# A hybrid decoder step: SyncE issues all MoBA pages, GpSimd all selected-value pages

**Trace summary.** How to read it: one execution, slowest core, us unless ns; L and a number is a source line. 1 busy time by engine, 2 the same in 40 slices (tenths; PEclk the granted TensorE clock), 3 DMA queues, 4 the chain that set the end, 5 groups by cost and what they waited for, 6 DMA issues and landing times.

```text
span 770.0 us, 17310 instructions
## 1 busy us (share of the span) xinstructions
PE 734.7 (95%) x6888; PEld 656.8 (85%) x6888; DVE 432.7 (56%) x746; ACT 286.1 (37%) x561; POOL 205.7 (27%) x281
## 2 busy tenths in 40 slices
PE   9999999988988799999999999999999999999994
PEld 8999989866564346589999999999999999999993
DVE  4878994655644442556866556433563355536366
ACT  5222334555553232533434454212341134323125
POOL 0000527012235783003747721001110012100433
PEclk9999999999999999999999999999999999999997
DMA  9656773387698998321432333322233322325002
GB/s 342 172 154 181 207 211 93 146 278 277 220 299 302 251 304 239 119 83 56 137 137 83 87 105 103 117 83 83 83 105 92 106 75 91 110 83 165 1 15 98
DMA packets 63979, 113.47 MB, mean 147 GB/s; under 512 B 17017, under 2 KB 36218, under 8 KB 63226
## 3 DMA queue, kind: packets, MB, share of 16 engines
q1 hardware_dynamic: 57370, 95.58, 40.6%
q0 software_dynamic: 6528, 16.78, 6.4%
HBM read 107.90 MB, written 6.52 MB: 149 GB/s over the span
## 4 chain that ended last, share of the span: by engine, by line
PE 78%; DVE 10%; issue 4%; ACT 3%; SPq 3%; DMA 2%; POOL 0%; ACTq 0%; DVEq 0%; POOLq 0%
PE psum L788 55%; PE psum L807 4%; PE psum L815 3%; PE psum L894 2%; DMA moba_hi<-in_moba_pages 2%; PE psum L928 2%; PE psum L1093 2%; PE psum L1081 1%; PE psum L863 1%; DVE yc L1681 1%; SPq L705 1%; DVE wL L1611 1%; PE psum L942 1%; SPq L627 1%; DMA moba_lo<-in_moba_pages 1%
## 5 line engine op out<-in xcount | busy, mean ns | idle before, releaser
L1611 DVE TENSOR_TENSOR wL<-raw,wH 128x1024 fp32r<-128x1024 f32 (+1 forms) x87 | 109.5, 1260 | 89.2 <-ACT wH L1246 89.2
L1246 ACT ACTIVATE wH<-raw 128x1024 fp32r<-128x1024 f32 (+1 forms) x87 | 88.8, 1021 | 101.6 <-PE psum L788 100.5
L788 PE MATMUL psum<-oxH,wH 128*128 128x260 f32 (+1 forms) x512 | 105.0, 286 | 0.7 <-DVE oxL L2035 0.5
L788 PE MATMUL psum<-oxH,wL 128*128 128x260 f32 (+1 forms) x512 | 103.9, 284 | 0.0
L788 PE MATMUL psum<-oxL,wH 128*128 128x260 f32 (+1 forms) x512 | 103.4, 283 | 0.0
L1575 POOL TENSOR_TENSOR hsq<-relu 128x520 f32<-128x520 f32 x32 | 33.8, 1056 | 217.9 <-ACT relu L1425 217.9
L788 PE MATMUL psum<-opH,wH 128*128 128x260 f32 x400 | 85.9, 296 | 3.6 <-DVE wL L1611 1.4
L788 PEld LDWEIGHTS psum<-oxH,wH 128*128 128x128 f32 x512 | 79.5, 189 | 2.5 <-issue 1.7
L788 PE MATMUL psum<-opH,wL 128*128 128x260 f32 x400 | 81.5, 286 | 0.0
L788 PE MATMUL psum<-opL,wH 128*128 128x260 f32 x400 | 81.0, 285 | 0.0
L788 PEld LDWEIGHTS psum<-oxL,wH 128*128 128x128 f32 x512 | 79.9, 190 | 0.0
(11 more groups left out here) (387 smaller groups left out, 1300.5 us busy)
## 6 DMA issues: line engine op xcount, KB each, us to landing
raw<-in_panels SPq DMA_DIRECT2D x88, 512.0 KB, 3.6
nsa_ring<-in_nsa_pages SPq DMA_DIRECT2D x128, 96.0 KB, 2.2
moba_hi<-in_moba_pages SPq DMA_DIRECT2D x36, 256.0 KB, 5.1
moba_lo<-in_moba_pages SPq DMA_DIRECT2D x36, 256.0 KB, 4.7
moba_hi<-in_moba_pages POOLq DMA_DIRECT2D x28, 256.0 KB, 5.7
moba_lo<-in_moba_pages POOLq DMA_DIRECT2D x28, 256.0 KB, 5.3
xres<-in_xT SPq DMA_DIRECT2D x8, 260.0 KB, 4.9
xres<-in_xT SPq DMA_DIRECT2D x1, 2080.0 KB, 9.6
```

The costliest lines, as they stand in the source:

```text
L788: last = mm(out[:, hf, 0:cols], w, x[:, k, hf * HALF:hf * HALF + cols], start=(t == 0 and j == 0), stop=(t == KT - 1 and j == 2))
L1246: fn(wtiles(0, n).rearrange("p a b -> p (a b)")[:, cols], raw[:, n % NRAW, cols], ACT.Copy).then_inc(h_done, 1)
L1611: tt(wtiles(1, n).rearrange("p a b -> p (a b)")[:, cols], raw[:, n % NRAW, cols], wtiles(0, n).rearrange("p a b -> p (a b)")[:, cols].bitc ...
```

**Old kernel.**

- time, median of 3 runs: 768.91 us (768.2 to 770.05)
- profiled execution: time, span: 771.64 us, 770.0 us
- PE (TensorE matmul) busy: 734.7 us, 95%
- DVE (VectorE) busy: 432.7 us, 56%
- ACT (ScalarE) busy: 286.1 us, 37%
- POOL (GpSimd) busy: 205.7 us, 27%
- chain that ended last: PE 78%, DVE 10%, issue 4%, ACT 3%, SyncE's queue 3%, DMA 2%
- DMA: 113.47 MB, mean 147 GB/s

**Task.**

```python
# selected branch of native sparse attention: 16 blocks of 64 rows, chosen per query
kg, vg = ks[bi, idx], vs[bi, idx]
sc = jnp.einsum('bqhd,bqjsd->bqhjs', q, kg) * ATTN_SCALE
p2 = masked_softmax(sc.reshape(b, c, h, k * l), mask.reshape(b, c, 1, k * l))
o_sel = jnp.einsum('bqhjs,bqjsd->bqhd', p2.reshape(sc.shape).astype(q.dtype), vg)
# MoBA: blocks of 256 keys, the top 3 past blocks plus the own one
_, top = lax.top_k(s, min(MOBA_TOPK, nb))
kg, vg = kp[bi, idx, :, hi], vp[bi, idx, :, hi]
o_moba = jnp.einsum('bqhjs,bqjsd->bqhd', p.reshape(sc.shape).astype(q.dtype), vg)
# mixer, then a feed-forward layer of width 4096
mix = jnp.concatenate([y_conv, o_nsa, o_moba, y_pool], axis=-1) @ lw['w_out']
x = layer_norm(ALPHA * x + mix, lw['ln1_g'], lw['ln1_b'])
ff = jnp.square(jax.nn.relu(x @ lw['w_up'])) @ lw['w_down']
```

**Change tried.** SyncE issues both units of a pair, eight pages in a row, at step `mp`; GpSimd's part of MoBA's pages and its two semaphores go. All sequences of the selected values go to GpSimd, whose first group waits for the page table and for the last input panel.

```diff
-SELV_POOL = (1, 3, 5, 6)
+SELV_POOL = tuple(range(B))
...
-        moba_odd = [sem(f"moba_odd_pages{i}") for i in range(2)]
...
                 elif kind == "mp" and 2 * n + 4 < MU:
-                    ids = pages(4 * (2 * n + 4), 4)
+                    ids = pages(4 * (2 * n + 4), 8)
                     sp_.wait_ge(mp_mm, n + 1)
-                    load_unit(2 * n + 4, ids)
+                    load_unit(2 * n + 4, ids[:4])
+                    load_unit(2 * n + 5, ids[4:])
...
-                        if e and n >= 2:
-                            pe.wait_ge(moba_odd[n % 2], 64 * (n // 2))
-                        else:
-                            pe.wait_ge(moba_in[u % 4], 64 * (u // 4 + 1))
+                        pe.wait_ge(moba_in[u % 4], 64 * (u // 4 + 1))
...
-                if kind == "mp" and 2 * n + 5 < MU:
+                if kind == "selv" and n // 4 in SELV_POOL:
+
                     if n == 0:
                         pool.wait_ge(ids_in, 16)
-                    q = 2 * n + 5
-                    ids = pool_pages(4 * q)
-                    pool.wait_ge(mp_mm, n + 1)
-                    for j, v in enumerate(ids):
-                        pool.dma_start(moba_ring[q % 4][:, j, :],
-                                       a["moba_pages"][bass.ds(v, 1)].rearrange("a p n -> (a p) n")).then_inc(moba_odd[q % 4 // 2], 16)
-                if kind == "selv" and n // 4 in SELV_POOL:
-
-                    if n == 4:
                         pool.wait_ge(mm_done, N_IN_PANELS)
                     pool.wait_ge(mp_mm, MB1 + n // SELV_T - 1)
                     for p, v in enumerate(pool_pages(n * 4), n * 4):
```

**Estimate beforehand.** GpSimd's issue of 128 value pages was to bound the kernel, making the eighth sequence's pages 13.5 us late for TensorE: 768.9 + 13.5 + 0.5 - 1 = about 782 us, 8 times in 10 between 776 and 788.

**Effect.** The edit cost 1.7% of the run time.

The changed kernel takes 783.35 us (median of 4 runs, 783.21 to 784.86) against 769.47 us before (4 runs): ratio 1.0171, 95% interval 1.0148 to 1.0194. Its profiled execution took 783.42 us with a span of 781.7 us. That of the kernel before took 771.64 us, 2.2 us above its median, so the two spans differ by 11.7 us while the medians differ by 13.9 us.

What follows compares the result with a forecast made beforehand.

Steps and rivals of the forecast that it cites:

- 32 groups x 2.69 us: GpSimd's issue of all 128 value pages, four per group: 86.1 us, beginning no earlier than the last input panel's end.
- Catching up behind the stall: Time regained after TensorE's stall for the late value pages: minus 1 us.
- Plus 0.5 us in the panels: In the input panels, eight pages in a row from SyncE end later than four beside four: plus 0.5 us.
- The landing of the last page: From issue of the last value page at about 318.9 us, 4.4 us to landing at about 323.3 us.
- The seventh product: TensorE's value product of the seventh sequence: its pages are there at 312.5 us, six late.
- What comes back on SyncE's side: SyncE no longer issues value pages ahead of MoBA pages: at most 5 us back, disappearing in the stall.
- The other side: GpSimd, freed of MoBA waits, issues a page in about 0.57 us; pages in time, about 765 us; faster 0.07.

**Why the prediction was right, and where its parts were off.**

**The cause.** The change makes GpSimd issue all 128 selected-value pages, and its issue time sets the end of the attention: the value product of the eighth sequence, a step of TensorE, waits for that sequence's last page. GpSimd issues four in 2.69 us, from 232.02 to 320.00 us; the last page lands at 321.51 us and the eighth value product, which had run at 309.75 us, runs at 321.55 us. The kernel takes 783.35 us instead of 769.47. With the pages of three of the eight sequences left out and nothing else altered, the kernel took 766.09 us, a ratio of 0.9944 (0.9918 to 0.997) to the kernel before, and the eighth product ran at 304.19 us. With the same bytes in 32 issues of four pages instead of 128 of one, no product waited for value pages, and the time was that of before (ratio 1.0013). So it is the time of the 128 issues, with the page numbers loaded for them, and not the bytes.

**Why the same work takes longer in other hands.** From the end of the panels on, 128 value pages and 48 MoBA pages (pairs 10 to 15) have to be issued. Before, each engine had 88 of them: GpSimd 88 / 4 x 2.69 = 59 us of issue, SyncE 53 us (41.2 us for its 64 value pages, 12.3 us for its 24 MoBA pages). The change makes it 128 for GpSimd, 86 us, and 48 for SyncE, 27 us (4.0 to 5.0 us for each eight). Before, the eighth product ran 77 us after the end of the panels. GpSimd's list is now longer than that, and SyncE's is the short one. The Trainium skill (Perfetto Trace Analysis, section DMA Optimizations) says that balancing transfers over the engines that can issue them may help where descriptor generation is the limit. These traces agree: with 59 against 53 us of issue the kernel was 13.9 us faster than with 86 against 27 us.

**The sum.** I took 32 groups x 2.69 us from the end of the last panel plus one landing, 90.5 us in all. The mark for that end is the MoBA value product that follows the last panel, at 230.63 us in the kernel after; from its start to the last landing it is 90.9 us. From there to the eighth product it took 77.0 us before and 90.9 us after: plus 14.0 before rounding, where I had 13.5 and where the medians of the times say 13.9. The predicted 782 us stands against 783.35. The mechanism came as forecast; that the sum is so close is in part luck, as terms below missed by up to 2.7 us and cancelled.

**Terms that were off.**
- Catching up behind the stall, put at minus 1 us from no row: there is none. From the eighth product to the output projection it is 22.13 us against 22.15.
- Plus 0.5 us in the panels for eight pages in a row, from no row either: not seen. The MoBA value product at the end of the panels came 2.2 us earlier in the trace after, but a kernel whose program up to there is that of before had it at 230.61 us too, so nothing there can be put down to the change.
- The landing of the last page: I took the median of 4.4 us, it was 2.04 us. The median of the trace before is of pages that landed while MoBA's 256 KB pages were also loaded; the last MoBA page of the kernel after was issued at about 292 us. What made up for it: the first page was issued 1.4 us after the mark (232.02 against 230.63 us), and with a few gaps the issue of the last page began 87.5 us behind that of the first, not within 86.1. The 2.4 us too much and the 2.7 us too little cancel by luck. The Trainium skill (DMA: Bandwidth & Descriptors, section Anatomy of one DMA) has for a transfer issued from GpSimd about 2.0 us and its bytes at 436 GB/s, an estimate of 2.08 us for 32 KB. The groups issued from 298 to 306 us had medians of 2.0 to 2.1 us, which agrees, but other pages took up to 7.1.
- The seventh product, put at 312.5 us: it ran at 315.11 us, 2.6 us later. Its last four pages landed in 7 us instead of 2, right after a transfer of 2080 KB had been issued. It did not move the end, as the eighth sequence's pages came later still, though only just: the eighth product waited 0.34 us for them.
- What comes back on SyncE's side, put at 5 us at most and lost in the stall: it was lost, and it was about 1.9 us. From the mark to the fifth value product it is 62.2 us against 64.1 before, with SyncE at the MoBA pages of pair 11 at 242.80 instead of 251.25 us, and 2.4 us of waits for MoBA pages instead of 6.6.
- The other side, in which GpSimd freed of MoBA's waits issues a page in 0.57 us: it did not happen. The 0.4 us ahead of each group of four stayed: 0.32 us of it are the loading of the next four page numbers, which the chain shows in GpSimd's own queue, and not a wait for MoBA.

**The clock.** In the stretch from 309 to 335 us the granted clock was 0.80 after and 1.00 before, around TensorE's waits. It shows in TensorE's work between them: 32 score products of MoBA took 1.94 us, where they took 1.08 before, and of the 15.8 us by which the way from the fifth to the eighth product grew, only 11.6 are waits. It costs nothing here: the eighth product still waits 0.34 us for its pages, so what stands before it would only have waited longer at full clock, and what comes behind takes as long as before.

**Each half alone is slower too, in another place.** With all MoBA pages on SyncE and the value pages divided as before, the kernel took 780.29 us (ratio 1.0122), with 12.0 us of waits (6.6 before) for MoBA pages that stood behind value pages in SyncE's list, and none for value pages. With all value pages on GpSimd and MoBA divided as before it took 809.5 us in one run. And with the whole change but 48 value pages given back to SyncE, 24 of them right ahead of the last pair's MoBA pages, it took 777.65 us (ratio 1.008): value waits gone, a MoBA wait of 5.3 us in their place. I had forecast 771, 796 and 765.5 us for these three: I had counted the length of the lists, and too little of what stands in each list behind what.

**What to carry to other kernels.**

Where transfers are small and many, add up for each issuing engine the number of its issues times the time of one, read from the trace, and set that against the stretch in which the data are wanted; what one engine is relieved of can be worth less than what the other can't keep up with. Look also at what stands ahead of each transfer that is wanted soon: here the last pair's MoBA pages were issued from 302.50 us on behind 24 value pages in SyncE's list, and from 287.67 us on without them. To test such a cause, take issues away rather than moving them to another list, or the experiment makes a new late one.

**What the runs showed of the hardware.**

- GpSimd needs 0.534 us to issue one page of 128 rows, 32 KB (0.538 for a MoBA page of 256 KB before), but only 0.747 us for four pages at a fixed place in one transfer of four times the bytes and rows. With the loading of page numbers a single page comes to 0.67 us, 2.69 us for four.
- Value pages that landed in 2.0 us were followed by value pages that took 7.0 us, issued right behind a 2080 KB transfer from SyncE.
- With four value pages per issue, so that 2.3 MB of them were issued within 16 us, MoBA pages issued in their midst landed 14.79 us after their last issue, where the trace before has at most 8.8 us for a page of that tile.
